# One packed gather for the first block's experts, in place of one gather per expert

**Profiler page.** How to read it: one execution, slowest core, us unless ns; L and a number is a source line. 1 busy time by engine, 2 the same in 40 slices (tenths; PEclk the granted TensorE clock), 3 DMA queues, 4 the chain that set the end, 5 groups by cost and what they waited for, 6 DMA issues and landing times.

```text
span 2131.8 us, 27912 instructions
## 1 busy us (share of the span) xinstructions
PE 1897.8 (89%) x10445; PEld 1010.2 (47%) x10446; DVE 573.0 (27%) x1121; ACT 386.8 (18%) x700; POOL 9.2 (0%) x25
## 2 busy tenths in 40 slices
PE   8999998999998998999877898989989778888786
PEld 6674545666655785554433334333444323333333
DVE  2374533222215024341421212121122212211213
ACT  1222202222121014431111101111111111111101
POOL 1000000000000000000000000000000000000000
PEclk9999999999999999999989899999999998999998
DMA  8764256999975363112569997798999999999980
GB/s 284 273 225 166 83 197 219 369 376 375 371 270 196 101 232 122 60 60 79 211 257 415 416 415 320 281 418 354 415 416 413 414 415 413 415 405 416 416 347 20
DMA packets 175508, 620.85 MB, mean 291 GB/s; under 512 B 12254, under 2 KB 21149, under 8 KB 142537
## 3 DMA queue, kind: packets, MB, share of 16 engines
q1 hardware_dynamic: 174896, 616.90, 74.4%
q10 hardware_dynamic: 408, 0.74, 0.1%
HBM read 616.56 MB, written 1.05 MB: 290 GB/s over the span
## 4 chain that ended last, share of the span: by engine, by line
PE 77%; DMA 14%; issue 4%; DVE 3%; ACT 2%; ACTq 0%; DVEq 0%; SPq 0%
DMA ring<-exp_w 14%; PE pairs L2213 13%; PE pairs L1817 11%; PE pairs L1808 7%; PE pairs L2134 5%; PE pairs L2313 4%; PE pairs L2342 4%; PE pairs L2370 4%; PE pairs L2333 3%; PE pairs L1870 3%; PE pairs L2062 3%; PE pairs L2163 3%; PE pairs L2299 2%; PE pairs L2216 2%; PE pairs L2358 2%
## 5 line engine op out<-in xcount | busy, mean ns | idle before, releaser
L2213 PE MATMUL pairs<-ring,r_at 128*32 128x512 f32 (+1 forms) x2176 | 354.6, 655 | 82.5 <-DMA ring<-exp_w 43.3
L2213 PEld LDWEIGHTS pairs<-ring,r_at 128*32 128x32 f32 (+1 forms) x2176 | 87.4, 123 | 239.4 <-issue 227.5
L1817 PE MATMUL pairs<-ring,x_T 128*128 128x512 f32 (+1 forms) x416 | 158.3, 537 | 2.1 <-ACT x_T L917 1.5
L2313 PE MATMUL pairs<-ring,r_big 128*32 128x512 f32 (+1 forms) x896 | 123.4, 595 | 32.4 <-issue 32.4
L1808 PE MATMUL pairs<-x_T,ring 128*128 128x256 f32 x656 | 146.6, 385 | 6.1 <-DVEq L1043 5.4
L1808 PEld LDWEIGHTS pairs<-x_T,ring 128*128 128x128 f32 x656 | 126.1, 193 | 25.2 <-DVEq L1043 6.0
L1476 DVE TENSOR_SCALAR r_big<-r_u,rank 128x128 f32 x66 | 15.9, 283 | 447.4 <-PE pairs L2181 421.9
L2342 PEld LDWEIGHTS pairs<-r_big,r_mix 128*128 128x128 f32 x1056 | 125.4, 195 | 18.6 <-issue 18.6
L2370 PE MATMUL pairs<-r_at,r_big 128*128 128x512 f32 x256 | 126.1, 638 | 8.4 <-issue 8.2
L2342 PE MATMUL pairs<-r_big,r_mix 128*128 128x128 f32 x1056 | 125.7, 278 | 2.6 <-DVE r_big L1476 2.6
L2134 PE MATMUL pairs<-ring,r_at 128*64 128x256 f32 x1024 | 113.3, 379 | 1.7 <-ACT r_at L860 1.7
(11 more groups left out here) (390 smaller groups left out, 1950.8 us busy)
## 6 DMA issues: line engine op xcount, KB each, us to landing
ring<-exp_w SPq DMA_DIRECT2D x192, 2048.0 KB, 20.4
ring<-w_in SPq DMA_DIRECT2D x23, 2048.0 KB, 9.0
ring<-w_gate SPq DMA_DIRECT2D x16, 2048.0 KB, 11.5
ring<-w_up SPq DMA_DIRECT2D x16, 2048.0 KB, 13.6
ring<-w_down SPq DMA_DIRECT2D x16, 2048.0 KB, 9.7
ring<-mod_w SPq DMA_DIRECT2D x12, 2048.0 KB, 14.7
ring<-w_out SPq DMA_DIRECT2D x4, 2048.0 KB, 7.7
ring<-w_branch SPq DMA_DIRECT2D x3, 2048.0 KB, 11.0
```

The lines of the kernel that those rows point to most:

```text
L1817: ins = mm(out[:, t, 0:n], xT[:, k, P * t:P * t + P], w[:, k, c0:c0 + n], start=(k == 0), stop=(k == nk - 1 and bias is None))
L2213: mm(out, stat(k), w_[:, k % 2, 512 * q:512 * q + 512], start=(k == 0), stop=False)
L2313: ins = mm(ps[2][w * x:w * x + w, 512 * o_:512 * o_ + 512], HTF[:, at:at + w], w_[:, f, 512 * o_:512 * o_ + 512], start=(half == 0 and f % ...
```

**Old kernel.**

- device time, three runs: 2128.97 us (2120.64 to 2130.69)
- profiled execution, span: 2131.8 us
- PE busy: 1897.8 us (89%)
- VectorE, ScalarE busy: 573.0 us, 386.8 us
- HBM read: 616.56 MB, 290 GB/s over the span
- chain that ended last, by engine: PE 77%, DMA 14%, issue 4%, DVE 3%, ACT 2%
- first experts: first up product to the last down product's end: 340.2 to 611.0 us
- granted TensorE clock, 360 to 600 us: 1.00

**Reference program.**

```python
e_val, e_idx = lax.top_k(e_in_group, MOE_TOPK)            # MOE_TOPK = 2
e_w = jax.nn.softmax(e_val, axis=-1) * g_pw
expert_id = g_sel * MOE_EXPERTS_PER_GROUP + e_idx
combine = jnp.sum(jax.nn.one_hot(expert_id, MOE_EXPERTS, dtype=F32) * e_w[..., None], axis=-2)
out = jnp.zeros_like(h)
for e in range(MOE_EXPERTS):                              # 16
    he = jax.nn.silu(h @ w_gate[e]) * (h @ w_up[e])       # 1024 -> 512
    out = out + combine[..., e:e + 1].astype(h.dtype) * (he @ w_down[e])
```

**Patch.** The chosen rows of all sixteen experts are numbered through in expert order, 512 in all (256 rows, two each). They are gathered in four pieces of 128 (`gather_piece`) by picks `PA` into `XGA`, two pieces before the first expert and two inside it. An expert's `XG` is then a copy of 128 columns of `XGA` from its first number (`bases`), which the ranking step now also computes with two more matmuls. The per-expert gather goes; the turning of the picks moves from behind the down product to before it, and its PSUM place from pair 1 to pair 0. The first expert no longer scatters an empty output. The loads of the weights are as before.

```diff
             def expert1(i, par, j, e, size, size_before):
 
-                buf = par % 2
                 pe.wait_ge(sem("xg_ready1"), e + 1)
+                if e:
+                    pe.wait_ge(sem("pickT_ready1"), e + 1)
                 half_up(j, value_of(j, i, 3), ps[0], size)
-                pe.wait_ge(sem("pickT_ready1"), e + 1)
+                if e == 0:
+                    pe.wait_ge(sem("piece_ready"), 1)
                 half_up(j + 1, value_of(j + 1, i, 3), ps[1], size)
-                scatter1(e, size_before)
+                if e:
+                    scatter1(e, size_before)
+                else:
+                    for piece in (2, 3):
+                        gather_piece(piece)
                 pe.wait_ge(sem("hidden_ready1"), e + 1)
                 turn_hidden(size)
-                gather1(e + 1, 1 - buf)
-                pe.wait_ge(sem("outputs_added1"), e + 1)
+                pe.wait_ge(sem("picked1"), e + 1)
+                turn_picks1(par % 2, size)
+                if e:
+                    pe.wait_ge(sem("outputs_added1"), e)
+                else:
+                    pe.wait_ge(sem("piece_ready"), 4)
                 pe.wait_ge(sem("hiddenT_ready1"), e + 1)
                 half_down(j + 2, value_of(j + 2, i, 3), size)
-                turn_picks1(buf, size)
...
-                gather1(0, 0)
+                for piece in range(2):
+                    gather_piece(piece)
...
-            def gather1(e, buf):
-
-                pe.wait_ge(sem("picked1"), e + 1)
+            def gather_piece(j):
+
+                pe.wait_ge(sem("piece_picked"), j + 1)
                 for k in range(KD):
                     for t in range(NT):
-                        ins = mm(ps[0][:, P * k:P * k + P], HT[:, t, P * k:P * k + P], pick[:, buf, t],
+                        ins = mm(ps[j][:, P * k:P * k + P], HT[:, t, P * k:P * k + P], PA[:, j, t],
                                  start=(t == 0), stop=(t == NT - 1))
                 ins.then_inc(sem("gathered1"), 1)
```

ScalarE's side and VectorE's:

```diff
+            def expert_rows(e, between):
 
                 def body(w):
                     act.wait_ge(PD, 3 * e + (n_s1 + 1))
                     act.wait_ge(sem("sg_free"), e + 1)
-                    s.activation(SG[:, 0:4 * w], ps[0][:, 0:4 * w], ACT.Silu).then_inc(gate_free, 1)
-                    turned(1, 0, e, w)
-                    by_size(act, size_next, rows_of(1, e + 1))
-                    outputs_and_picks(1, e, w, 3 * e + (n_s1 + 3))
+                    s.activation(SG1[:, 0:4 * w], ps[0][:, 0:4 * w], ACT.Silu).then_inc(gate_free, 1)
+                    between()
+                    turned1(e, w)
+                    s.copy(XG, XGA[:, :, bass.ds(base_of(act, e + 1), P)]).then_inc(sem("xg_ready1"), 1)
+                    act.wait_ge(sem("pick_turned1"), e + 1)
+                    s.copy(pickT, ps[0][:, 0:256]).then_inc(sem("pickT_ready1"), 1)
+                    n = 512 if w == H2 else 1024
+                    act.wait_ge(PD, 3 * e + (n_s1 + 3))
+                    s.copy(YS[:, 0:n], ps[2][:, 0:n]).then_inc(sem("ys_ready1"), 1)
...
+            def last_pieces():
+
+                for j in (2, 3):
+                    piece_copied(j, gathered(j))
+                act.wait_ge(sem("piece_ready"), 4)
+
+            link(s.copy(XG, gathered(0)), "xg_ready1")
+            piece_copied(1, gathered(1))
+            piece_copied(0, XG)
+            expert_rows(0, last_pieces)
+            with looped(act, 1, n1_exp) as e:
+                expert_rows(e, lambda: None)
...
+            def pieces_picked():
+
+                for q in range(2):
+                    ins = v.tensor_tensor(out=picked_slots[:, q], in0=one[q], in1=later, op=ALU.mult)
+                link(ins)
+                link(v.tensor_reduce(out=slot_q, in_=picked_slots.rearrange("p q t e -> p (q t) e"), axis=AX.X, op=ALU.add))
+                link(v.scalar_tensor_tensor(out=slot_in_piece, in0=over(io32[:, 0:4].unsqueeze(2), [P, 4, 4]),
+                                            scalar=-float(P), in1=over(slot_q.unsqueeze(1), [P, 4, 4]), op0=ALU.mult,
+                                            op1=ALU.add))
+                for j in range(4):
+                    for t in range(NT):
+                        ins = v.tensor_scalar(PA[:, j, t], iota, slot_in_piece[:, j, t:t + 1], None, ALU.is_equal)
+                    link(ins)
+                    for t in range(NT):
+                        ins = v.scalar_tensor_tensor(out=PA[:, j, t], in0=iota, scalar=slot_in_piece[:, j, NT + t:NT + t + 1],
+                                                     in1=PA[:, j, t], op0=ALU.is_equal, op1=ALU.add)
+                    ins.then_inc(sem("piece_picked"), 1)
```

More of the change, by code:

```diff
@@ L82, in build @@
         modT = sb("mod_T", 32)
-        eps = sb("eps", 2)
+        singles = sb("singles", 4)
+        eps, cb2T, spare = singles[:, 0:2], singles[:, 2:3], singles[:, 3:4]
         dtb, alog, dsk = sb("dt_bias_b", 16), sb("a_log_b", 16), sb("d_skip_b", 16)
@@ L89, in build @@
         cb2 = sb("cmp_b2_b", 64)
-        cb2T = sb("cmp_b2_T", 1)
         cw2 = sb("cmp_w2", 4 * 64).rearrange("p (j k n) -> p j k n", j=2, k=2)
@@ L105, in build @@
         sizes = sb("sizes", 34, mybir.dt.int32)
+        bases = sb("bases", 17, mybir.dt.int32)
         r_big = sb("r_big", R_BIG)
@@ L163, in build @@
         HT = XN
+        XGA = r_big[:, 6144:11264].rearrange("p (k s) -> p k s", k=KD)
+        SG1 = r_big[:, 2048:3072]
+        PA = r_u[:, 1024:2048].rearrange("p (j t s) -> p j t s", j=4, t=NT)
         used[0] = 0
@@ L421, in build @@
         stackI = sb("stacked_ident", 32)
-        spare = sb("act_spare", 1)
         f16 = st[:, 68:84].rearrange("p (t n) -> p t n", t=NT)
@@ L432, in build @@
         sum2 = rt_s[:, 192:194]
+        base1 = r_big[:, 512:628]
+        later = base1[:, 84:116].rearrange("p (t e) -> p t e", t=NT)
+        picked_slots = base1[:, 0:64].rearrange("p (q t e) -> p q t e", q=2, t=NT)
+        slot_q = base1[:, 64:68]
+        slot_in_piece = base1[:, 68:84].rearrange("p (j c) -> p j c", j=4)
         n_vec, n_small, n_p = 11, 19, 24
@@ L451, in size_of, with base_of @@
             return eng.value_load(sizes[0:1, bass.ds(e + 1, 1)], min_val=0, max_val=4)
+        def base_of(eng, e):
+            return eng.value_load(bases[0:1, bass.ds(e, 1)], min_val=0, max_val=2 * T)
         def looped(eng, start, end):
@@ L851, in _, with rows_of2, turned1 @@
             link(s.activation(exps1, exps1, ACT.Exp), "route_exped")
[L853 to L867, removed]
+            def rows_of2(e):
+                act.wait_ge(sem("gathered2"), e + 1)
+                s.copy(XG, ps[1].rearrange("p (k s) -> p k s", k=KD)).then_inc(sem("xg_ready2"), 1)
+            def turned1(e, w):
+                act.wait_ge(sem("hidden_turned1"), e + 1)
+                s.copy(HIDT[:, 0, 0:4 * w], ps[1][:, 0:4 * w]).then_inc(sem("hiddenT_ready1"), 1)
             def hidden_T2(e, w):
@@ L883, in hidden_T2, with outputs_and_picks2, piece_copied, gathered @@
                 ins.then_inc(sem("hiddenT_ready2"), 1)
-            def outputs_and_picks(b, e, w, pd_down):
-                n = 512 if b == 1 and w == H2 else 1024
-                if b == 1 or w != T:
+            def outputs_and_picks2(e, w, pd_down):
+                if w != T:
                     act.wait_ge(PD, pd_down)
[L890 to L898, removed]
+                    s.copy(YS, ps[2]).then_inc(sem("ys_ready2"), 1)
+                act.wait_ge(sem("pick_turned2"), e + 1)
+                s.copy(pickT, ps[0][:, 512:768]).then_inc(sem("pickT_ready2"), 1)
+            def piece_copied(j, src):
+                s.copy(XGA[:, :, P * j:P * j + P], src).then_inc(sem("piece_ready"), 1)
+            def gathered(j):
+                act.wait_ge(sem("gathered1"), j + 1)
+                return ps[j].rearrange("p (k s) -> p k s", k=KD)
+            def expert_rows(e, between):
                 def body(w):
@@ L902, in body @@
                     act.wait_ge(sem("sg_free"), e + 1)
-                    s.activation(SG[:, 0:4 * w], ps[0][:, 0:4 * w], ACT.Silu).then_inc(gate_free, 1)
-                    turned(1, 0, e, w)
-                    by_size(act, size_next, rows_of(1, e + 1))
-                    outputs_and_picks(1, e, w, 3 * e + (n_s1 + 3))
-                by_size(act, size, body)
+                    s.activation(SG1[:, 0:4 * w], ps[0][:, 0:4 * w], ACT.Silu).then_inc(gate_free, 1)
[7 more added lines that the diff above has]
+                    s.copy(YS[:, 0:n], ps[2][:, 0:n]).then_inc(sem("ys_ready1"), 1)
+                by_size(act, size_of(act, e), body)
+            def last_pieces():
[8 more added lines that the diff above has]
+                expert_rows(e, lambda: None)
             products("ptr")
@@ L1005, in _ @@
             link(s.activation(lg2, lg2, ACT.Exp), "route2_exped")
-            rows_of(2, 0)(P)
+            rows_of2(0)
             with looped(act, 0, NE2) as e:
@@ L1019, in body @@
```

(46 more changed lines are left out.)

**Effect.** About level: a run takes 0.35% more time than it did.

The changed kernel takes 2135.27 us (median of 18 runs, 2132.83 to 2147.74) against 2129.32 us before (18 runs, 2119.82 to 2143.11). The ratio is 1.0035, 95% interval 1.0019 to 1.0050: slightly slower, by 4 to 11 us. In the pair of profiled executions the spans are equal (2132.0 and 2131.8 us), because stretches that the change doesn't touch came out shorter in the second: the last of the ranking matmuls that both kernels have end at 331.4 us before and at 325.6 us after. So the stage is compared by itself, from that point on.

The account below looks back on a forecast made before the run. TensorE was taken to set the pace in the first block's expert loop. Savings of 19 us, less 4.7 us at the start and 3 us in the first expert, left about 12 us: 2117 us, between 2101 and 2132.

Parts of the forecast that it names:

- What bounds the stage: Loop over the first block's sixteen experts: TensorE sets the pace, 16.79 us an expert, through gather and down product, 3.58 us each.
- the wait for the addition: Before each down product: with the 3.6 us gather gone, TensorE meets VectorE's 2.73 us addition, getting back about 0.85 us.
- The picks' turning: Between down product and next expert: moving it into the wait frees most of 0.44 us.
- Together 1.3 us an expert, fifteen times: minus 19 us: Fifteen passes of the expert loop: the gather's return and the moved turning of the picks save 19 us in all.
- The start and the first expert: Before and in the first expert: start moves by 4.7 us; two more gathers plus copies there add 3 us.
- The transfers, the named rival: Weight loads in the expert loop: 375 GB/s fills the queue; holding 16.8 us a pass gives 2138 us; no separate chance given.

**Why the prediction missed: the wait was priced, the clock behind it was not.**

**The main cause.** In the changed kernel TensorE stands idle for 2.0 us in each of fifteen passes, until VectorE has added the last expert's rows; the granted clock then falls to half, and the down product takes 5.35 us instead of 3.65. That is 1.7 us in fourteen of the fifteen passes, some 23 us in all, and it turns a gain of some 20 us into a loss of 6. The proof: with two useless matmuls put into the gap, all else as changed, the down product took 3.65 us again, a pass 15.52 us instead of 17.23, and the kernel 2109.3 us instead of 2135.3. The kernel before takes 2129.3 us.

**What bounds the stage, right.** The prediction said that TensorE sets the pace and that with the gather gone it would meet the wait for the addition, getting back 0.85 us of the gather's 3.6 and no more. Measured, the down product starts 11.88 us after the start of the expert's first matmuls (422.43 less 410.55) where it was 12.77 (421.35 less 408.58): 0.9 us.

**The picks' turning, right in size.** Turning the matrix of the picks, moved into the wait, was to free most of 0.44 us. From the down product's start to the next expert it was 4.02 us before (421.35 to 425.37); with the clock held up by the two useless matmuls it is 3.65: 0.4 us. Such a pass is 15.52 us; the prediction's figure was 16.79 less 1.3, or 15.5.

**The step that failed: "Together 1.3 us an expert, fifteen times: minus 19 us".** The forecast was 2117 us, between 2101 and 2132; measured were 2135.3. This step took the down product behind the wait at its old 3.58 us. The term missing was the clock: plus 1.7 us a pass. The passes gave nothing back: the fifteen behind the first expert, up to the end of the last down product, took 3.6 us more than before (257.1 for 253.5), where 19 us less was forecast. The kernel before never showed this, as its clock was 1.00 all through the stage, where TensorE was never idle for long.

The gather by itself is what had kept the clock up. With only the gathers inside the passes taken out of the kernel before, and no packing at all, the down product took 5.35 us in most passes and the stage 14 us more. Its gap was longer, 2.7 us, so its cost is not that of the change, but the mechanism is the same.

In the changed kernel the granted clock, cut into half microseconds, is 1.00 up to 422.5 us, 0.50 from 423.0 to 426.0 and 1.00 again from 426.5 on, with 0.80 and 0.78 in the two slices in which it changed. It falls so in fourteen of the fifteen passes, each time between 0.3 us before the down product starts behind the gap and 1 us after, and those down products take 5.2 us or more. The Trainium skill, "TensorE: Matmul & The Clock Gate", section "What's actually happening", has the clock as one of two levels, 1.2 or 2.4 GHz, which agrees. Its section "HAM oscillation — how this bites in real kernels" describes a loop in which each pass waits, TensorE is throttled again and the next pass's work starts cold, every time. The trace agrees on this pattern. It differs on the length: by the section's rule an idle gap of 2.0 us is still harmless, and here it cost the clock, so the measurement decides.

**The start and the first expert, right.** Two gathers ahead of the first expert in place of one, and two more inside it, were forecast to cost 4.7 and 3 us; measured, 4.8 and 2.4 us.

**The transfers, the named rival, not the cause.** The prediction held 375 GB/s, 16.8 us a pass, for what the queue gives. In the changed kernel no weight is waited for, nor with the two useless matmuls, at 15.52 us a pass. Where the down product waited for only half of the addition, a pass fell to 14.2 us, weights were waited for in the second half of the stage, and the queue then gave 392 GB/s, or 16.1 us a pass. So 375 was what TensorE asked for (6.29 MB in 16.79 us); what the queue can give in this stage lies at least 4% higher. The time named in case the transfers held the pace, 2138 us, lies near the measured 2135, but another mechanism led there, so that is luck.

**What stays open.** The stage is 9.8 us longer in one pair of profiled executions, and the medians of the whole kernel differ by 6. The interval of 4 to 11 us holds both, so there may be nothing to explain. In one pass of the fifteen the down product behind a gap of 2.1 us took only 3.65 us, and the clock stayed at 1.00. In that pass the matmuls that scatter the last expert's rows, ahead of the gap, took 3.00 us for 1.99 at a clock recorded as 1.00. No run shows why that pass differs.

**What to carry to other kernels.**

Work of TensorE that hides a wait can do two things: it fills the time, and it keeps the clock up. Before taking it away, look for what TensorE will wait for next, and price the matmuls behind a gap of 2 us at half clock until a trace shows otherwise. Shortening the wait is the other way: waiting for just the half of the addition whose banks are overwritten made the gap 0.8 us and kept the clock, and gave 24 us against the changed kernel; a filler of the gap's length gave 26. With four and five runs of them, the two can't be told apart.

**What the runs showed of the hardware.**

- A gap of 2.0 us in each pass of 17 us lost the clock in fourteen passes of fifteen. Gaps of 0.8 us never cost it, nor did seven waits for weights of up to 1.6 us.
- The transfer rate can rise although the DMA engines show as fully busy: 375 GB/s at a DMA share of 1.03 in the kernel before (400 to 560 us, 13.7 us from issue to landing for the up weights), 392 GB/s at 1.04 where the down product waited for half of the addition (460 to 560 us, 23.2 us). A share of 1.0 was no proof of a limit. That the greater number outstanding raised the rate is likely and not shown.
- A float32 matmul of 128x512 with all 128 columns is carried out as two and takes 0.9 us (four of them 3.63 us). The down product's eight, with 64 columns each, are sixteen records of 592 ns each and take 3.65 us, as two run side by side.
